# GpSimd takes columns 1216 to 2047 of the low part of every weight unit of the input projection

## The diff under test

`pool_from(u)` gives the column from which GpSimd computes the low part. It gave 1216 for unit 1 only (256 for unit 0); now it gives 1216 for units 1 to 18. VectorE computes columns 0 to 1215 of these units and GpSimd 1216 to 2047, at the place where its program already calls `lo(u)`. TensorE and the loads also wait for GpSimd's count of finished parts, which `pool_units` derives from `pool_from`.

```diff
 def pool_from(u):
 
-    return 256 if u == 0 else POOL_FROM if u < 2 else UW
+    return 256 if u == 0 else POOL_FROM if u < U_PROJ + 2 else UW
```

## What the kernel has to compute

```python
h = rms_norm(x, norm1)
qa, ka, va, qi, ki, wi, qb, kb, vb, ga, gb = split(h @ w_in)     # D_MODEL 1024
# A: top-256 keys by indexer score (64 for the prompt), then softmax attention
score = einsum('btsh,bth->bts', relu(einsum('bthd,bsd->btsh', qi, ki)), wi)
_, idx = top_k(score, n_sel)
# B: softmax attention on the own block and the top 3 past blocks of 256 keys
# sample tokens read 1024 past keys and values each from a paged cache
merged = sigmoid(ga) * (o_a @ w_proj_a) + sigmoid(gb) * (o_b @ w_proj_b)
x = x + merged @ w_out
x = x + conv_ffn(rms_norm(x, norm2))
```

## The kernel as it stood

| what | value |
|---|---|
| time of the profiled execution, and its span | 508.11 us, 506.3 us |
| busy over the span: TensorE, weight loads, VectorE, ScalarE, GpSimd | 459.8, 428.0, 344.0, 263.5, 92.1 us |
| 100.00 to 112.50 us: TensorE, VectorE, GpSimd busy | 7.64, 11.71, 3.31 us |
| 187.50 to 200.00 us: the same | 12.05, 9.19, 6.22 us |
| 200.00 to 212.50 us: the same | 12.49, 6.41, 5.34 us |
| gathers of values that waited for TensorE's row scores of branch B | begin at 177.64 and 192.26 us |
| value product on the chain of waits, x64 | begins at 207.94 us |

### Profiler output for the unedited kernel

One profiled execution on the slowest core, in us unless ns is written; L12 is line 12 of the kernel. 1 busy time (PEld: TensorE's weight loads), 2 busy tenths in 40 slices (PEclk: granted clock), 3 DMA queues, 4 the chain that ended last, 5 costly groups with the idle time before them and its releaser, 6 DMA issues.

```text
span 506.3 us, 9883 instructions
## 1 busy us (share of the span) xinstructions
PE 459.8 (91%) x3884; PEld 428.0 (85%) x3884; DVE 344.0 (68%) x707; ACT 263.5 (52%) x523; POOL 92.1 (18%) x97
## 2 busy tenths in 40 slices
PE   2799799959988899998898999999999999979997
PEld 2688698849877677787898988999999999979996
DVE  3565847788987356454577788888887888853341
ACT  4644444525655366556545555665566666543250
POOL 3370221030300026200047346000000010110000
PEclk9999989999999899999898999999999999999999
DMA  9995656325822269873234566565666654445501
GB/s 267 312 349 157 177 193 219 95 61 199 262 84 84 84 194 269 246 184 111 84 116 134 166 169 166 155 179 167 170 187 190 193 177 146 149 164 164 168 23 43
DMA packets 97715, 84.27 MB, mean 166 GB/s; under 512 B 3070, under 2 KB 90614, under 8 KB 97662
## 3 DMA queue, kind: packets, MB, share of 16 engines
q1 hardware_dynamic: 90786, 64.09, 43.8%
q0 software_dynamic: 5248, 18.88, 11.2%
q10 hardware_dynamic: 1636, 0.69, 0.5%
HBM read 81.73 MB, written 2.10 MB: 166 GB/s over the span
## 4 chain that ended last, share of the span: by engine, by line
PE 48%; DVE 22%; ACT 15%; issue 12%; POOL 2%; ACTq 1%; DVEq 0%; POOLq 0%
PE pw L989 32%; ACT whi L686 10%; DVE wlo L1433 6%; DVE cv L1843 2%; DVE glo L1849 2%; PE pw L1146 2%; DVE cv L1840 2%; PE pw L1051 1%; PE pw L1199 1%; PE pw L1117 1%; PE pw L1098 1%; PE pw L1062 1%; PE pw L1182 1%; POOL gates L624 1%; DVE cnt L1546 1%
## 5 line engine op out<-in xcount | busy, mean ns | idle before, releaser
L1433 DVE TENSOR_TENSOR wlo<-raw,whi 128x2048 fp32r<-128x2048 f32 (+3 forms) x59 | 131.9, 2236 | 60.4 <-ACT whi L686 59.9
L686 ACT ACTIVATE whi<-raw 128x2048 fp32r<-128x2048 f32 (+2 forms) x59 | 110.1, 1867 | 40.0 <-PE pw L989 40.0
L989 PE MATMUL pw<-xhi,wlo 128*128 128x264 f32 x360 | 111.2, 309 | 6.3 <-DVE xlo L1713 2.8
L989 PE MATMUL pw<-xlo,whi 128*128 128x264 f32 x360 | 104.0, 289 | 0.0
L989 PE MATMUL pw<-xhi,whi 128*128 128x264 f32 x360 | 103.8, 288 | 0.0
L989 PE MATMUL pw<-nhi,wlo 128*128 128x264 f32 x320 | 91.6, 286 | 1.1 <-POOL nlo L665 0.8
L989 PE MATMUL pw<-nhi,whi 128*128 128x264 f32 x320 | 90.6, 283 | 0.0
L989 PE MATMUL pw<-nlo,whi 128*128 128x264 f32 x320 | 90.6, 283 | 0.0
L989 PEld LDWEIGHTS pw<-xhi,wlo 128*128 128x128 f32 x360 | 69.7, 194 | 13.6 <-issue 10.4
L989 PE MATMUL pw<-ghi,wlo 128*128 128x264 f32 x240 | 70.0, 292 | 6.2 <-POOL glo L659 2.7
L989 PEld LDWEIGHTS pw<-xlo,whi 128*128 128x128 f32 x360 | 69.9, 194 | 0.1
(11 more groups left out here) (337 smaller groups left out, 700.4 us busy)
## 6 DMA issues: line engine op xcount, KB each, us to landing
raw<-in_w_up SPq DMA_DIRECT2D x44, 512.0 KB
raw<-in_w_in SPq DMA_DIRECT2D x10, 1024.0 KB
raw<-in_w_down SPq DMA_DIRECT2D x8, 1024.0 KB
raw<-in_w_in SPq DMA_DIRECT2D x13, 512.0 KB
raw<-in_w_out SPq DMA_DIRECT2D x4, 1024.0 KB
raw<-in_w_down SPq DMA_DIRECT2D x4, 768.0 KB
raw<-in_w_proj_a SPq DMA_DIRECT2D x4, 512.0 KB
raw<-in_w_proj_b SPq DMA_DIRECT2D x4, 512.0 KB
```

Of the source, the lines that this page charges most:

```text
L686: nc.scalar.activation(split_part(whi, u, 0, n), raw_part(u, 0, n), ACT.Copy).then_inc(hi_done, 1)
L989: ins = nc.tensor.matmul(bank[:, col:col + T], weight(w, k), x[:, chunk(k), :], start=(first and n == 0 and q == 0), stop=(last_ and n == ...
L1433: nc.vector.tensor_tensor(split_part(wlo, u, 0, n), raw_part(u, 0, n), split_part(whi, u, 0, n).bitcast(F32), ALU.subtract).then_inc(lo_do ...
```

## Forecast, written ahead of the run

VectorE's threshold search was taken to bound the kernel from about 90 to 185 us, nearly full TensorE after 187. 508.0 - 2.8 - 1.5 (VectorE's relief) + 1.3 (gather stall) = 505.0 us, 8 in 10 between 501.5 and 508.8.

## Measured

Run time went up by 3.6%.

The changed kernel takes 526.8 us (526.27 to 527.98) against 508.1 us for the kernel before on the same chip: slower by 18.7 us, ratio 1.0364 (95% interval 1.0337 to 1.039). In the profiled execution the span is 524.1 us, the mean granted clock of TensorE 0.971 where it was 0.985.

The account below looks back on a forecast made before the run.

Parts of the forecast that it names:

- What bounds the kernel there, and what VectorE's relief is worth: Units 2 to 18: VectorE's threshold search holds TensorE up from about 90 to 185 us; relief worth 2.8 plus 1.5 us.
- GpSimd's own time: GpSimd's low part of 832 columns takes about 2.1 us; unit ready no later, with room even at 4 us.
- The step that failed: Low parts of units 2 to 18: 17 units give back some 16 us of VectorE, with no cost to VectorE counted.
- The term for the gathers: Gathers queue behind GpSimd's low parts that wait for ScalarE; 1.3 us of stall allowed, around products at 193.5 and near 208.
- the strongest way to the other side: Value gathers some 8 us later miss products by 2 to 3 us at three places: about 511 us; chance of slower 0.20.
- median landing time: A gather behind GpSimd's low parts takes 5.9 us to land in the median, 12.0 at worst.

## Afterwards

### Why the prediction was wrong

The prediction was 505.0 us, 3 us faster, with a range up to 508.8; the kernel takes 526.8 us against 508.1. The main cause, about 13 us, is that GpSimd's subtraction holds VectorE up while it reads SBUF; the second, about 9 us, is one wait of TensorE for two gathers that stood behind such a subtraction in GpSimd's program. Point by point:

- **What bounds the kernel there, and what VectorE's relief is worth: right.** The prediction said that TensorE waits for VectorE's threshold search there, and that 0.93 us less of VectorE per unit would shorten the path by 4.3 us. A share of 1216 columns took VectorE 1.43 us and one of 1152 columns 1.36, for 2.29 whole, so 0.86 to 0.93 us less. With these columns simply dropped (15 units, no engine computing them) the kernel took 504.9 us against 507.9, and with GpSimd writing zeros in their place in all 17 units 505.3 against 508.9: 3.0 and 3.6 us. The mechanism was right and the size near.
- **GpSimd's own time: the duration near, the readiness wrong, at no cost that the trace shows.** It was to take about 2.1 us for 832 columns, and the unit was to be ready no later than before. It takes 1.97 us where nothing holds it, but 3.21 where VectorE's share began just ahead: the unit is then ready 3.3 us after its high part, where VectorE alone needed 2.3. In the trace of the changed kernel no matmul waited for it. The 2.20 us from which the estimate came is the mean of two instructions, 2.30 us for 768 columns and 2.10 for 896; that the shorter one took longer was a sign.
- **The step that failed: GpSimd's subtraction was taken as free for VectorE.** The prediction asked only whether the unit would be ready, "even if it stretches", that is whether a busy VectorE slows GpSimd; it had no term for GpSimd holding VectorE. This is the main cause of the loss. A VectorE instruction with two SBUF operands that begins while GpSimd's subtraction runs does not end before it: a step of the threshold search took 2.02 us for 0.38, one two columns wide 1.16 us for 0.16. With GpSimd only writing, VectorE was busy 13.9 us less than before (330.1 for 344.0); with GpSimd subtracting it was busy 16.8 us more than that (346.9). On the path the holding costs about 13 us: with each unit's gathers issued ahead of GpSimd's subtraction the kernel took 517.5 us, 9.7 more than the kernel before; with writes of about the same length in its place (GpSimd busy 122.0 us for 129.7) it took 3.6 us less than before.
- **The term for the gathers was mis-sized, and sought at the wrong place.** The prediction saw that gathers would stand behind low parts that wait for ScalarE, all some 8 us later, and allowed 1.3 us, with stalls of 2 to 3 us at three value products as the strongest way to the other side. Measured: 8.5 us when only the wait was added to GpSimd's program (516.4 us against 507.9), 9.1 us as the difference between the changed kernel and the one whose gathers do not stand behind the low parts. The products of branch A waited for no gather. All of it falls on TensorE's fourth value product, whose last two gathers began at 210 and 212 us before and at 234 and 235 us after; with the wait alone the last still began 11.9 us later. The prediction worked out new starts for the gathers of 177.64 and 192.26 us and none for these two. Its median landing time, 5.9 us, did not fit the last one either, which took 12.0 us to land before the change and 9.85 after it. To the 7.75 us of idle time come the slow matmuls after it, 3.64 us for 1.89 at a granted clock of 0.73 in that slice.

The kernel before already shows the step that failed. Near its start it splits a low part of one unit between the two engines, 768 columns on GpSimd and 256 on VectorE (GpSimd's timeline, then VectorE's):

```profile
10.19 2.30 POOL L554 TENSOR_TENSOR wlo<-raw,whi 128x768 fp32r<-128x768 f32 x1 [8.10 <-ACT whi L686]
```

```profile
10.94 1.83 DVE L1433 TENSOR_TENSOR wlo<-raw,whi 128x256 fp32r<-128x256 f32 x1
```

VectorE's 256 columns take 1.83 us and are done 0.3 us after GpSimd's 768. From 1.43 us for 1216 columns and 2.29 for 2048, an estimate for 256 alone is 0.4 us.

Put together: 3.6 us given back, 13.3 us for VectorE held by GpSimd's reading, 9.1 us for the two late gathers: 508.1 - 3.6 + 13.3 + 9.1 = 526.9, for 526.8. The three terms are differences between these very kernels, so the sum has to close; what checks them are the 3.0 us of the dropped columns and the 8.5 us of the wait alone. The 13 us come from runs with intervals of about 1.2 to 1.6 us to each side.

Part of both losses is TensorE's clock. The mean granted value is 0.971 in the profiled execution of the changed kernel and 0.985 in that of the kernel before; it is 0.977 in every run with the gathers first, and 0.980 to 0.989 with writes in place of the subtraction. Between the profiled executions of these last two kernels lie 15.1 us of span. TensorE is busy 6.5 us longer in the slower one (465.7 us for 459.2) with the same matmuls, and idle 8.6 us longer. So an estimate is that somewhat under half of the 13 us is slower matmuls, and the rest waiting.

The Trainium skill bears on the failed step: its page "SBUF — State Buffer", section "Who interferes with whom", says that a VectorE instruction with two SBUF inputs contends with a GpSimd instruction that reads SBUF, and not with one that only writes. The runs agree: 2.01 us beside a subtraction, 0.39 us beside a write. By that rule the two shares of a subtraction run one after the other, and the trace shows it: begun 0.05 us apart at 218 us, VectorE's took its 1.43 us and GpSimd's 3.21 for 1.97. Split at 1216 columns, such a unit is ready later than with VectorE alone.

### What to carry to other kernels

Before work goes from VectorE to GpSimd, look at what VectorE's neighbouring instructions read: if they take two operands from SBUF and GpSimd's new instruction reads SBUF as well, the two take turns. The price is up to GpSimd's whole duration each time (1.97 us here; over the 17 units VectorE lost 1.0 us each on average), for 0.86 to 0.93 us saved. A mixed mean in the profile (2.20 us over two forms) can hide that this already happens: take the two forms apart and look at what the other engine does beside each. An instruction added to an engine that also issues transfers delays each transfer behind it by its wait, not only by its duration: follow every transfer to its user, and take the landing time of that transfer (12.0 us here), not the median of all (5.9). A run that drops the moved work, one that keeps only its wait, and one that replaces it by pure writes separate the three parts in three runs.

### What the runs showed of the hardware that was not expected

The holding goes by order of start. When VectorE's subtraction began first (218.02 us, GpSimd's at 218.07), VectorE ran at full speed and GpSimd's took 3.21 us; when GpSimd's began first (76.74 us, VectorE's at 76.86), GpSimd's took 1.96 us and VectorE's 3.13, for 1.43 alone. In the timeline of the changed kernel, VectorE first and then GpSimd first:

```profile
218.02 1.43 DVE L1433 TENSOR_TENSOR wlo<-raw,whi 128x1216 fp32r<-128x1216 f32 x1 [1.30 <-ACT whi L686]
```

```profile
218.07 3.21 POOL L554 TENSOR_TENSOR wlo<-raw,whi 128x832 fp32r<-128x832 f32 x1 [3.35 <-ACT whi L686]
```

```profile
76.74 1.96 POOL L554 TENSOR_TENSOR wlo<-raw,whi 128x832 fp32r<-128x832 f32 x1 [10.16 <-ACT whi L686]
```

```profile
76.86 3.13 DVE L1433 TENSOR_TENSOR wlo<-raw,whi 128x1216 fp32r<-128x1216 f32 x1
```

A write of GpSimd's can hold VectorE too: with GpSimd only writing zeros, two scalings of a 128x256 tile by a column took 0.84 and 1.03 us for 0.35, while the instructions with two SBUF operands beside these writes ran at their usual speed.

The issue of a gather is held as well when it begins after VectorE's subtraction. In the kernel before, one that began at 108.58 us, beside VectorE's subtraction of 107.78 to 110.07 us, took 2.30 us and ended 0.8 us behind it; the next, with no subtraction beside it, took 0.94:

```profile
108.58 2.30 POOL L573 DMA_INDIRECT ring<-in_cache_b_k,index  x1 [26.56 <-PE pw L1080]
111.18 0.94 POOL L573 DMA_INDIRECT ring<-in_cache_b_k,index  x1 [0.30 <-issue]
```

The one at 198.53 us took 2.81 us beside the subtraction that ended at 200.53, again 0.8 us behind its end. The same section of the Trainium skill's "SBUF — State Buffer" tells of a probe in which VectorE's `tensor_tensor` did not stall DMA; here the issue of a gather waits for its end, and the measurement decides. The two gathers so held took 1.4 and 1.9 us longer to issue, which is a term to look at wherever GpSimd issues gathers beside a long subtraction on VectorE.
